# Seeking repeated expert rows among all 4096 picks of a core instead of among 1024

**Profiler page.** The page is one execution under the profiler, slowest core; times in us unless marked ns, Lnnn a source line. Parts: engine busy times, 40 slices in busy tenths (PEclk is TensorE's granted clock), DMA queues, the critical chain, the costliest instruction groups (busy, mean ns, idle before and its releaser), DMA issues.

```text
span 467.2 us, 6873 instructions; the slowest of 8 cores (464.0 to 467.2 us)
## 1 busy us (share of the span) xinstructions
PE 300.5 (64%) x2926; PEld 154.0 (33%) x2926; DVE 235.3 (50%) x479; ACT 57.8 (12%) x146; POOL 97.8 (21%) x80
## 2 busy tenths in 40 slices
PE   1799999899999999989687330400000052666584
PEld 0344437374657555542233110200000021332132
DVE  4300162413312111110206107999999999999973
ACT  1422212112121111220002000200000000100000
POOL 1000000000000000000100660745566742562000
PEclk9999999999999999978665755555555556899578
DMA  8999999999999999999999999999999999999991
GB/s 204 334 344 344 337 344 339 308 329 339 339 346 349 334 348 314 346 331 331 344 343 343 341 332 341 316 339 345 340 346 344 340 335 327 324 323 347 330 320 59
DMA packets 22144, 152.32 MB, mean 326 GB/s; under 512 B 2813, under 2 KB 3229, under 8 KB 4012
## 3 DMA queue, kind: packets, MB, share of 16 engines
q1 hardware_dynamic: 12384, 87.17, 55.6%
q0 software_dynamic: 9360, 64.40, 40.8%
q10 hardware_dynamic: 370, 0.32, 0.2%
HBM read 154.32 MB, written 0.26 MB: 331 GB/s over the span
## 4 chain that ended last, share of the span: by engine, by line
PE 37%; DVE 28%; DMA 16%; issue 4%; ACT 1%; another core or an unknown queue 1%; POOL 0%; DVEq 0%; ACTq 0%; POOLq 0%
DVE rows L1158 14%; DMA rows<-peer_v,value_row 8%; DMA ring<-w_query 8%; PE bank L1336 7%; PE bank L1402 6%; PE bank L1303 5%; DVE unread L1114 5%; PE bank L1182 3%; PE bank L1430 3%; PE bank L1235 3%; PE bank L1544 2%; PE bank L1188 2%; DVE row_coef L1138 1%; PE bank L1507 1%; DVE matched L1136 1%
## 5 line engine op out<-in xcount | busy, mean ns | idle before, releaser
L1158 DVE CUSTOM_DVE_ANT_0 rows<-rows,x_rep 128x2048 f32<-128x2048 f32 x32 | 72.3, 2284 | 0.0
L1556 PE MATMUL bank<-row_coef,group 128*128 128x128 f32 x16 | 6.1, 479 | 88.5 <-DVE row_coef L1103 88.5
L571 POOL DMA_INDIRECT rows<-peer_u,pick_row x32 | 45.9, 1433 | 66.1 <-DVE pick_row L1086 43.2
L1544 PE MATMUL bank<-rows,row_coef 128*32 128x256 f32 x512 | 46.0, 475 | 15.4 <-DMA rows<-peer_v,value_row 11.3
L567 POOL DMA_INDIRECT rows<-peer_v,value_row x31 | 44.4, 1433 | 35.9 <-DVE pre L1158 27.4
L541 POOL TENSOR_TENSOR rms<-rms,mhalf 128x4 f32<-128x4 f32 x1 | 1.0, 1015 | 183.1 <-DVE rms L987 183.1
L1138 DVE TENSOR_REDUCE row_coef<-matched 128x32 f32<-128x32 f32 (+31 forms) x32 | 33.6, 1051 | 1.1
L1556 PEld LDWEIGHTS bank<-row_coef,group 128*128 128x128 f32 x16 | 3.8, 296 | 91.7 <-DVE row_coef L1103 91.7
L1544 PEld LDWEIGHTS bank<-rows,row_coef 128*32 128x32 f32 x512 | 19.6, 131 | 40.1 <-issue 19.3
L1225 PE MATMUL bank<-ring,hT 128*128 128x512 f32 x64 | 31.8, 642 | 0.3 <-ACT hT L595 0.3
L1402 PE MATMUL bank<-probsT,h 128*128 128x512 f32 (+2 forms) x72 | 31.6, 565 | 0.0
(11 more groups left out here) (212 smaller groups left out, 368.0 us busy)
## 6 DMA issues: line engine op xcount, KB each, us to landing
ring<-w_q SPq DMA_DIRECT2D x16, 1024.0 KB, 30.0
ring<-w_v SPq DMA_DIRECT2D x16, 1024.0 KB, 29.0
ring<-w_out SPq DMA_DIRECT2D x16, 1024.0 KB, 12.2
ring<-w_query SPq DMA_DIRECT2D x16, 1024.0 KB, 23.8
ring<-w_k SPq DMA_DIRECT2D x12, 1024.0 KB, 32.6
ring<-w_k_rot SPq DMA_DIRECT2D x4, 1024.0 KB, 20.6
h<-x SPq DMA_DIRECT2D x4, 512.0 KB, 7.5
keysT<-keys_t SPq DMA_DIRECT2D x1, 1024.0 KB, 16.3
```

The source lines that it names most:

```text
L571: nc.gpsimd.indirect_dma_start(rows[g % ROW_SLOTS][:], None, peer_u, bass.IndirectOffsetOnAxis(pick_row[:, k:k + 1], 0)).then_inc(row_in[g ...
L1158: nc.vector.tensor_tensor_reduce(u_rows[:], u_rows[:], x_rep[:], 1.0, 0.0, ALU.mult, ALU.add, pre[:, k:k + 1]).then_inc(dotted, 1)
L1544: ins = nc.tensor.matmul(bank[V_BANKS[i]][n * OWN:(n + 1) * OWN, 0:HALF_W], row_coef[:, k, :], rows[v_at(k) % ROW_SLOTS][:, c:c + HALF_W], ...
```

**Starting point.**

- median of three runs: 468.41 us
- the profiled execution: 469.01 us; span of its slowest core 467.2 us (464.0 to 467.2)
- read from HBM: 154.32 MB, 331 GB/s over the span
- busy of the span: PE 64%, DVE 50%, POOL 21%, ACT 12%
- DMA busy tenths in 40 slices: 8999999999999999999999999999999999999991
- DVE busy tenths in 40 slices: 4300162413312111110206107999999999999973
- L1136, DVE, matched: 32 passes: 24.6 us busy
- L1544, PE, peer_v rows times coefficients: 512 matmuls: 46.0 us busy

**Task.**

```python
q = (xt @ w_query).reshape(T, 8, 2, 128)               # 8 heads
s = einsum('thcd,hcnd->thcn', q, sub_keys)             # two lists of 128 key scores per head
sv, si = lax.top_k(s, 16)
cand = sv[:, :, 0, :, None] + sv[:, :, 1, None, :]
top_s, pos = lax.top_k(cand.reshape(T, 8, 256), 16)    # 16 experts per token and head
idx = take_along_axis(si[0] * 128 + si[1], pos)        # in 0 .. 16383
g = softmax(top_s)
a = g * gelu(einsum('tkd,td->tk', peer_u[idx], xt))    # one row of peer_u per pick
y = einsum('tk,tkd->td', a, peer_v[idx])               # one row of peer_v per pick
out = layer_norm(ALPHA * h + y)
```

**Change tried.** All 128 partitions now see all pick numbers of the core: ScalarE lays them on a diagonal, TensorE spreads them with a matrix of ones, and they are kept as uint16 (`all_ids`, 128 x 32 x 128). For each pick j VectorE compares them with its own number in at most two parts (`compare`), from pick j on, into 0/1 values in bf16; a triangle (`upper`) rules out earlier partitions within pick j itself. ScalarE adds up the 0/1 values (`counts`), which says whether a pick occurs elsewhere; a repeated pick gets a number past the end. The coefficient is cut into three bf16 parts by masks of bits, and TensorE multiplies them with the 0/1 tensors (`multiply`) and turns the sums back (`turn_sums`); so `row_coef` comes in two halves of 16 picks instead of pick by pick. The dots 0 to 5 are put ahead of the second head's picks. The filling matmuls beside the last rows are gone. The first comparison stands behind dot 8, the first row numbers are settled behind dot 12 (before: behind dot 3).

```diff
-    coefs_of = over("coefs_of", [P, PICKS, OWN], KEYS + 4 * KB)
-    ids_of = over("ids_of", [P, PICKS, OWN], SMALL + 2 * KB)
-    matched = over("matched", [P, PICKS, OWN], SMALL + 6 * KB)
-    unread = [over(f"unread{i}", [P, PICKS, OWN], SMALL + (6 + 2 * i) * KB, BF16) for i in range(2)]
-    own_ids = over("own_ids", [P, PICKS, OWN], SMALL + 6 * KB)
-    later = over("later", [P, PICKS, OWN], Q_TILES)
-    group = over("group", [P, P], SMALL + 10 * KB)
-    assert Q_TILES + 4 * KB <= Q_TILES_END and SMALL + 10 * KB + 4 * P <= RING
+    all_ids = over("all_ids", [P, PICKS, P], SMALL + 2 * KB, U16)
+    E_AT = (KEYS + 4 * KB, Q_TILES, Q_TILES + 4 * KB)
+    same_row = [over(f"same_row{i}", [P, SPLIT, P], E_AT[i], BF16) for i in range(3)]
+    laid_ids = [over(f"laid_ids{i}", [P, BUNCH, P], Q_TILES + 2 * i * KB) for i in range(4)]
+    laid_coefs = [over(f"laid_coefs{i}", [P, BUNCH, PARTS, OWN], (SMALL + 10 * KB, Q_TILES + 8 * KB)[i], BF16)
+                  for i in range(2)]
+    SPARE = [CAND, PICK_EQ]
+    unread = [over(f"unread{i}", [P, SPLIT * P], SPARE[i], U8) for i in range(2)]
+    summed = [over(f"summed{i}", [PARTS * OWN, BUNCH * P], SPARE[i]) for i in range(2)]
...
-    COEFS_AFTER = 20
-    SPREAD_FIRST, SPREAD_AT = 6, (4, 8)
+    EARLY, REPEATS_AFTER, SETTLED_AFTER = 6, 8, 12
+    FIRST_VALUES = 20
...
-    V_BANKS, FILL_BANK = (2, 4), 6
-    FILLED_ROWS, FILLERS = 5, 2
-    ID_BANKS, COEF_BANKS = (0, 5), (7, 1, 0, 5)
+    V_BANKS = (1, 2)
+    TURNED_BANKS = (0, 4)
+    ID_BANKS = (0, 2, 3, 5, 7, 1, 4, 6)
     DIL_SCALE, DIFF_SCALE = DH ** -0.5, DIFF_DQ ** -0.5
-    def coef_bank(i):
-        return bank[COEF_BANKS[i % len(COEF_BANKS)]][:, 0:P]
+    def parts_of(j):
+        return [(half, max(j, half * SPLIT)) for half in range(2) if j < (half + 1) * SPLIT]
+    def part_number(j, half):
+        return 2 * j + half if j < SPLIT else SPLIT + j
+    def same_part(j, half, first, last):
+        tile = same_row[part_number(j, half) % len(same_row)]
+        return tile[:, first - half * SPLIT:last - half * SPLIT, :]
...
+                act.wait_ge(pick_ready, u + 1)
+                for g in range(u * TOPK // BUNCH, (u + 1) * TOPK // BUNCH):
+                    if g >= len(laid_ids):
+                        act.wait_ge(ids_spread, g - len(laid_ids) + 1)
+                    for b in range(BUNCH):
+                        i = g * BUNCH + b - u * TOPK
+                        ins = nc.scalar.activation(laid_ids[g % len(laid_ids)][:, b, :], ident, ACT.Copy,
+                                                   scale=pick_id[:, u, i:i + 1])
+                    ins.then_inc(ids_laid, 1)
+            act.wait_ge(residual, 1)
+            for g in range(BUNCHES):
+                act.wait_ge(ids_spread, g + 1)
+                nc.scalar.copy(all_ids[:, g * BUNCH:(g + 1) * BUNCH, :],
+                               bank[ID_BANKS[g]][:].rearrange("p (k q) -> p k q", k=BUNCH)).then_inc(ids_out, 1)
+            def counts(j):
+                for half, first in parts_of(j):
+                    n = part_number(j, half)
+                    act.wait_ge(compared, n + 1)
+                    if n >= 2:
+                        act.wait_ge(counted, n - 1)
+                    if j >= SPLIT:
+                        act.wait_ge(sums_turned, SPLIT // BUNCH)
+                    last = (half + 1) * SPLIT
+                    nc.scalar.activation(unread[n % 2][:, 0:(last - first) * P],
+                                         same_part(j, half, first, last).rearrange("p k q -> p (k q)"), ACT.Copy,
+                                         accum_out=alike[:, half, j:j + 1]).then_inc(counted, 1)
+            def sums_copied(half):
+                act.wait_ge(multiplied, part_number((half + 1) * SPLIT - 1, half) + 1)
+                act.wait_ge(counted, part_number((half + 1) * SPLIT - 1, 1) + 1)
+                for g in range(half * SPLIT // BUNCH, (half + 1) * SPLIT // BUNCH):
+                    if g >= 2:
+                        act.wait_ge(sums_turned, g - 1)
+                    nc.scalar.copy(summed[g % 2][:], bank[g][0:PARTS * OWN, :]).then_inc(sums_out, 1)
...
+                if u == 0:
+                    nc.vector.memset(eps[:], LN_EPS).then_inc(eps_filled, 1)
+                    dve.wait_ge(x_out, N)
+                    for i in range(EARLY):
+                        dot(i)
+                else:
+                    nc.vector.tensor_scalar(final[:], h1[:], ALPHA, None, ALU.mult).then_inc(residual, 1)
...
             def coefficients(i):
+                k = slice(i * WIDE_BUNCH, (i + 1) * WIDE_BUNCH)
+                dve.wait_ge(gelued, i + 1)
+                if i > 0:
+                    dve.wait_ge(coef_laid, 2 * i)
+                done(nc.vector.tensor_tensor(coef[:, k], acts[:, k], gate[:, k], ALU.mult))
+                rest = coef[:, k]
+                for part in range(PARTS - 1):
+                    done(nc.vector.tensor_scalar(coef_parts[:, part, :].bitcast(U32), rest.bitcast(U32), 0xFFFF0000, None,
+                                                 ALU.bitwise_and))
+                    left = coef_rest[:] if part == 0 else coef_parts[:, 2, :]
+                    done(nc.vector.tensor_tensor(left, rest, coef_parts[:, part, :], ALU.subtract))
+                    rest = left
+                shape = [P, BUNCH, PARTS, OWN]
+                for g in (2 * i, 2 * i + 1):
+                    if g >= len(laid_coefs):
+                        dve.wait_ge(multiplied, part_number((g - 1) * BUNCH - 1, 1) + 1)
+                    of_g = slice(g % 2 * BUNCH, (g % 2 + 1) * BUNCH)
+                    nc.vector.tensor_tensor(laid_coefs[g % len(laid_coefs)][:],
+                                            same[:, 0:OWN].unsqueeze(1).unsqueeze(1).broadcast_to(shape),
+                                            coef_parts[:, :, of_g].rearrange("p s k -> p k s").unsqueeze(3).broadcast_to(shape),
+                                            ALU.mult).then_inc(coef_laid, 1)
+            def compare(j):
+                for half, first in parts_of(j):
+                    n, last = part_number(j, half), (half + 1) * SPLIT
+                    if n >= len(same_row):
+                        dve.wait_ge(multiplied, n - len(same_row) + 1)
+                        dve.wait_ge(counted, n - len(same_row) + 1)
+                    ins = nc.vector.tensor_scalar(same_part(j, half, first, last), all_ids[:, first:last, :],
+                                                  pick_flat[:, j:j + 1], None, ALU.is_equal)
+                    if first == j:
+                        own_group = same_part(j, half, j, j + 1)[:, 0, :]
+                        done(ins)
+                        ins = nc.vector.tensor_tensor(own_group, own_group, upper[:], ALU.mult)
+                    ins.then_inc(compared, 1)
+            def settle(i):
                 k = slice(i * BUNCH, (i + 1) * BUNCH)
-                dve.wait_ge(gelued, i + 1)
-                done(nc.vector.tensor_tensor(coef[:, k], acts[:, k], gate[:, k], ALU.mult))
-                shape = [P, BUNCH, OWN]
-                nc.vector.tensor_tensor(row_coef[:, k, :], same[:, 0:OWN].unsqueeze(1).broadcast_to(shape),
-                                        coef[:, k].unsqueeze(2).broadcast_to(shape), ALU.mult).then_inc(coef_laid, 1)
-            def find_repeats(i):
-                if (i + 1) * BUNCH - 1 > COEFS_AFTER:
-                    dve.wait_ge(coef_ready, (i + 1) * BUNCH - 1 - COEFS_AFTER)
-                for k in range(i * BUNCH, (i + 1) * BUNCH):
-                    if k % BUNCH >= 2:
-                        dve.wait_ge(chain.sem, chain.n - 1)
-                    n = step_of(nc.vector.scalar_tensor_tensor(
-                        unread[k % 2][:, k:, :], ids_of[:, k:, :], pick_flat[:, k:k + 1], later[:, 0:PICKS - k, :],
-                        ALU.is_equal, ALU.mult, accum_out=repeats[:, k:k + 1]))
-                dve.wait_ge(chain.sem, n)
-                k = slice(i * BUNCH, (i + 1) * BUNCH)
-                done(nc.vector.scalar_tensor_tensor(last_id[:, k], repeats[:, k], float(EXPERTS), pick_flat[:, k],
-                                                    ALU.min, ALU.add))
-                nc.vector.tensor_copy(value_row[:, k], last_id[:, k]).then_inc(value_ready, 1)
+                dve.wait_ge(counted, part_number((i + 1) * BUNCH - 1, 1) + 1)
+                if i * BUNCH < SPLIT:
+                    done(nc.vector.scalar_tensor_tensor(repeated[:, k], alike[:, 0, k], 1.0, alike[:, 1, k],
+                                                        ALU.subtract, ALU.add))
+                    done(nc.vector.tensor_scalar(repeated[:, k], repeated[:, k], 1.0, None, ALU.min))
+                else:
+                    done(nc.vector.tensor_scalar(repeated[:, k], alike[:, 1, k], 2.0, 1.0, ALU.min, ALU.subtract))
+                nc.vector.scalar_tensor_tensor(value_row[:, k], repeated[:, k], float(EXPERTS), pick_flat[:, k],
```

(196 more changed lines are left out.)

10 lines of the change are left out of this document (3 added, 7 removed).

**Effect.** The kernel now needs 1.4% less time.

The changed kernel takes 462.98 us (median of six runs, 462.31 to 464.16). The kernel before took 468.41 us in the three runs ahead of the prediction; beside the changed one it was run three times more (485.77, 471.47 and 469.70 us). The 485.77 us fell in a slower state that any of these kernels shows now and then, and ratios are of the other runs. The ratio of the changed kernel to the one before is 0.9862, with a 95% interval of 0.983 to 0.9895. The measured time lies 1.5 us above the forecast of 461.5 us and inside its range of 456 to 469.

What follows compares the result with a forecast made beforehand. The core's DMA was taken to bound the stretch to about 455 us. 468.4 - 7.6 (fewer row bytes) + 1 (no fills) = 461.8, less a little: 461.5 us, range 456 to 469.

Steps and rivals of the forecast that it cites:

- the DMA limits the stretch: From first row fetch to about 455 us: the core's DMA bounds, share 0.99 to 1.01 at 335 to 337 GB/s.
- The number of rows: peer_v row fetches: repeats between groups of 32 partitions let about 311 more rows be left out, 2.55 MB.
- The time per row: Row-fetch queue: 2.55 MB fewer at 0.336 MB/us save 7.6 us.
- VectorE's work: VectorE: loses passes of 33.6, 22.7 and 24.6 us; compares, upper-triangle products and coefficient parts add some 45 us beside dots.
- The last dot: End of VectorE's dots: last one near 408 us, some 7 us later, but the queue should still hold rows.
- The step that failed: the early dots: Before the second picks: six early dots delay them by about 13 us, inside the 16 rows then queued.
- The other side: Compares at one element per cycle, last dot about 445 us, buffers late, DMA dry: about 485 us; slower 0.15.
- The fills: TensorE at the last rows: without fills they may cost 1 us more.

**Why the prediction was right, and where it was wrong.**

**The main cause.** The kernel is faster because it fetches fewer rows of peer_v in a stretch where the DMA is the limit. Averaged over the cores the row fetches fall from 64.57 to 61.91 MB, and the time from 468.41 to 462.98 us; to the runs of the old kernel on the same chip the ratio is 0.9862. With all 4096 peer_v rows fetched in both kernels (67.11 MB in the row-fetch queue of each) the changed one took 476.99 us and the old one 476.55 us: the whole difference is in the rows left out. One part of the change has to be there for it, the six early dots; without them nearly all of the gain is lost (below). That the DMA limits the stretch, at 335 to 337 GB/s, was read rightly from its share of 0.99 to 1.01. The Trainium skill (DMA: Bandwidth & Descriptors, section "Bandwidth") puts the memory's limit for one core at about 358 GB/s when both cores of a memory domain stream; the trace lies 6% below that.

**The number of rows.** The prediction estimated 311 more repeats from a uniform draw among 16384 experts; 325 were measured. Repeats between different heads are about as frequent as chance has it. Those within a group of heads are not: there were about 311 on average, where chance alone would give some 125.

**The time per row.** The prediction turned the bytes into 7.6 us. The row fetches' share of the DMA engines fell by 7.4 us, and the mean span by 6.7 us. The rest is at the end. In the last 20 us of the span the DMA's unused time, (1 - share) x 20 us averaged over the cores, was 9.5 us in the changed kernel and 9.8 us in the old one with all rows fetched, 10.6 us in the old kernel and 11.2 us in the changed one. Single cores of one kernel differ by up to 3.4 us in this. For core 4 the windows of the last 20 us are, in the order old kernel, changed kernel, and changed kernel with all rows:

```profile
444.00:464.00 20.00, 12.45 (x106) 6.27 (x102) 10.73 (x17) 0.29 (x1) 0.00 (x0) 0.84 0.44 151
...
438.70:458.70 20.00, 9.75 (x94) 3.18 (x82) 3.71 (x12) 0.29 (x1) 0.00 (x0) 0.67 0.39 142
...
453.20:473.20 20.00, 9.82 (x86) 3.26 (x82) 3.71 (x12) 0.29 (x1) 0.00 (x0) 0.59 0.56 195
```

In these four the idle end is longer the more rows are skipped, but that isn't the cause by itself: with each comparison made twice the kernel skips the same rows as the changed one and had 9.4 us unused. What makes the end less full stays open.

**VectorE's work.** The prediction counted about 45 us beside the dots. The comparisons took 28.0 us, the triangle products 7.2 us, the laid coefficients 4.1 us; small operations make up the rest, so the size was right. The comparison of 2048 elements took 747 ns and that of 128 took 252 ns, 0.26 ns an element, close to the half of 0.55 ns (the rate taken for f32) that had been assumed. The Trainium skill (VectorE: DVE Perf Modes, section "The perf-mode tier table") gives 693 ns for a one-source operation on 2048 bf16 elements in the fourfold mode; the trace agrees within 8%.

**The last dot.** The prediction had the last dot 7 us later than before, near 408 us. The stretch of the dots did grow by about that: from its first dot to the last the old kernel took 104 to 105 us, and the changed one with the early dots moved back behind the second picks took 110 to 111 us. In that time VectorE stands idle once for 4.9 us, between dots 24 and 25, waiting for an activation that ScalarE has queued behind counts and behind the copies of the first half of the sums. But in the changed kernel the last dot started at 394.1 to 398.6 us, where it had been 387.9 to 400.8 us before: no later than on the slower cores of before, since six dots now stand earlier.

**The step that failed: the early dots.** The prediction counted the six dots ahead of the second picks only as a delay of those picks by some 13 us, harmless because 16 rows were queued, and gave them no worth. Harmless it was: the second row numbers came 9 us later on average (293.1 to 297.5 us on the eight cores, 280.3 to 293.1 before), and the DMA stayed full. But the dots are also needed. With them moved back behind the second picks the kernel took 469.78 us (ratio 0.9978 instead of 0.9862). On the four cores whose dots then ended last (starting at 405 to 408 us) the DMA's share fell to between 0.63 and 0.82 from 390 to 410 us. The old kernel gained nothing from the same early dots (ratio 0.9992). They pay for the 6 us by which the change itself lengthens the stretch of the dots. Where the scores of the second head come late as well, by some 13 us on these four cores against the others, the sum of both is too much. That the forecast came out in spite of this step owes something to luck: the kernel happened to have the early dots, and the prediction didn't say that its 7.6 us hung on them.

**The other side.** The strongest way to a slower kernel was named rightly: late dots, late buffers, a dry DMA. Its price was too low. For a last dot at 445 us the prediction named 485 us; with each comparison made twice the last dot started at 421 to 424 us, and the kernel took 482.54 us already. That is about 20 us over the changed kernel for last dots some 25 us later than its own. The slack of the changed kernel ends between 401.7 us, where a last dot still left the DMA full (one core of the run with the fills put back), and 405 us, where it didn't.

**The fills.** The prediction added 1 us because the matmuls that filled TensorE's waits beside the last rows are gone. With them put back the ratio was 0.988 (464.86 us), and without them 0.9862, so that term is not there to be measured.

**What to carry to other kernels.**

Where the DMA is full, price a change by the bytes that it takes out of the queue. Then ask how late the work that frees buffers may end before the DMA runs dry, and whether the change moves it closer to that point. A change that moves work between engines can spend the slack which kept the queue full, and the DMA's share shows nothing until it is spent.

Test a gain by making the bytes equal in both kernels. If the times meet, the rest of the change is neutral as a whole; then take its parts away one by one to see on which of them that rests. A part that brings nothing alone can be what the rest depends on.

**What the runs showed of the hardware.**

A row left out of an indirect fetch by a number past the end costs the DMA next to nothing. With all rows fetched, the row queue held 197.8 us of the 16 engines on average for 8192 rows, 386 ns of one engine a row. The changed kernel skipped 637 rows, which at that price are 15.4 us, and its queue held 15.1 us less. The skipped rows seem still to be counted as packets under 512 bytes: there were 3067 of them on core 1, and 2481 with all rows, and the difference of 586 is the number of rows that core 1 skipped by its megabytes.

GpSimd's issue of an indirect fetch mostly took 0.93 to 0.99 us alone, and up to 3.1 us while VectorE ran its dots and comparisons. That the two engines get in each other's way is inferred from the coincidence; it wasn't isolated.
